# Key square sums by column groups, the clamped decay on VectorE, grams one block later, in a hybrid attention and delta-rule layer

**Profile.** The page is one execution under the profiler, slowest core; times in us unless marked ns, Lnnn a source line. Parts: engine busy times, 40 slices in busy tenths (PEclk is TensorE's granted clock), DMA queues, the critical chain, the costliest instruction groups (busy, mean ns, idle before and its releaser), DMA issues.

```text
span 367.3 us, 4660 instructions; the slowest of 8 cores (353.6 to 367.3 us)
## 1 busy us (share of the span) xinstructions
PE 316.0 (86%) x1898; PEld 189.2 (52%) x1898; DVE 147.1 (40%) x278; ACT 133.6 (36%) x259; POOL 60.9 (17%) x36
## 2 busy tenths in 40 slices
PE   2788797993999999999936999999959889999953
PEld 0137675682967866555616657677822223333210
DVE  2654415325056567988784001467650011000001
ACT  3823435897235575343453413414410001000001
POOL 1463222222022202222057200000100000000000
PEclk9899999999579999999985599999988999999998
DMA  7993999643022337657448226355999999999980
GB/s 170 308 348 130 239 253 290 223 172 138 35 89 95 161 114 288 252 215 286 162 121 273 96 86 259 130 214 191 314 319 327 355 336 338 352 342 345 329 342 31
DMA packets 14790, 83.27 MB, mean 227 GB/s; under 512 B 2576, under 2 KB 2864, under 8 KB 6448
## 3 DMA queue, kind: packets, MB, share of 16 engines
q1 hardware_dynamic: 12672, 79.96, 63.3%
q10 hardware_dynamic: 2096, 3.01, 3.3%
HBM read 82.69 MB, written 0.28 MB: 226 GB/s over the span
## 4 chain that ended last, share of the span: by engine, by line
PE 61%; DMA 14%; DVE 13%; ACT 8%; issue 2%; ACTq 1%; SPq 1%; DVEq 0%
PE ps L443 20%; PE ps L400 16%; DMA arena<-w_own 9%; PE ps L455 4%; DVE arena L1161 4%; DMA arena<-x_t 3%; ACT arena L850 3%; DMA scr_g<-arena 2%; PE ps L514 2%; PE ps L520 2%; PE ps L709 2%; PE ps L699 1%; ACT arena L835 1%; PE ps L529 1%; PE ps L638 1%
## 5 line engine op out<-in xcount | busy, mean ns | idle before, releaser
L443 PE MATMUL ps<-arena 128*64 128x512 f32 x376 | 88.4, 601 | 5.9 <-DMA arena<-w_own 5.0
L400 PE MATMUL ps<-h_hi,w_hi 128*128 128x512 f32 x128 | 53.5, 418 | 6.8 <-DVE arena L1161 4.8
L356 POOL TENSOR_TENSOR w_lo<-arena,w_hi 128x1024 fp32r<-128x1024 f32 x16 | 38.1, 2381 | 122.8 <-ACT w_hi L823 122.8
L443 PEld LDWEIGHTS ps<-arena 128*64 128x64 f32 x376 | 24.9, 137 | 53.3 <-issue 44.8
L400 PE MATMUL ps<-h_lo,w_hi 128*128 128x512 f32 x128 | 51.2, 400 | 0.0
L400 PE MATMUL ps<-h_hi,w_lo 128*128 128x512 f32 x128 | 51.2, 400 | 0.0
L1161 DVE SCALAR_TENSOR_TENSOR arena<-ps,arena 128x511 f32<-128x511 f32 (+2 forms) x48 | 35.9, 749 | 26.9 <-ACT arena L835 25.7
L400 PEld LDWEIGHTS ps<-h_hi,w_hi 128*128 128x128 f32 x128 | 24.6, 192 | 20.9 <-issue 12.8
L400 PEld LDWEIGHTS ps<-h_hi,w_lo 128*128 128x128 f32 x128 | 24.7, 193 | 5.6
L400 PEld LDWEIGHTS ps<-h_lo,w_hi 128*128 128x128 f32 x128 | 24.7, 193 | 4.8 <-issue 0.2
L835 ACT ACTIVATE arena<-ps,arena 128x512 f32<-128x512 f32 x16 | 10.9, 684 | 38.7 <-DVE ps L1150 38.6
(11 more groups left out here) (207 smaller groups left out, 408.3 us busy)
## 6 DMA issues: line engine op xcount, KB each, us to landing
arena<-w_own SPq DMA_DIRECT2D x56, 1024.0 KB, 11.1
late<-w_own SPq DMA_DIRECT2D x9, 1024.0 KB, 19.5
arena<-w_kv SPq DMA_DIRECT2D x16, 512.0 KB, 6.0
arena<-x_t SPq DMA_DIRECT2D x4, 512.0 KB, 9.4
arena<-scr_g ACTq DMA_DIRECT2D x4, 512.0 KB, 8.8
late<-row_params SPq DMA_DIRECT2D x1, 768.0 KB, 12.5
arena<-consts ACTq DMA_DIRECT2D x1, 424.0 KB, 9.4
arena<-x_own SPq DMA_DIRECT2D x1, 256.0 KB, 5.3
```

The source lines that it names most:

```text
L356: pool.tensor_tensor(w_lo[:, b % RK, :], raw[:, b % RK, :], w_hi[:, b % RK, :].bitcast(F32), ALU.subtract).then_inc(w_ok, 1)
L400: m = pe.matmul(out_ap, lhs[a], rhs[b], start=first and n == 0, stop=last and n == 2)
L443: m = pe.matmul(ps[64 * half:64 * half + 64, ACC_BANK[name], :], lhs(k), w[:, kk, 512 * half:512 * half + 512], start=k == 0, stop=k == to ...
```

**Starting point.**

- time, median of 3 runs: 367.63 us (365.32 to 369.86)
- the profiled execution: its time: 369.11 us
- its span on the slowest core: 367.3 us (353.6 to 367.3 over the cores)
- TensorE busy: 316.0 us, 86%
- VectorE busy: 147.1 us, 40%
- ScalarE busy: 133.6 us, 36%
- GpSimd busy: 60.9 us, 17%
- HBM read: 82.69 MB

**Computes.**

```python
dqkv = jax.nn.silu(causal_short_conv(dqkv, conv_w))          # 4 taps
dq, dk, dv = split(dqkv); dq, dk = l2_normalize(dq), l2_normalize(dk)
beta = sigmoid(db);  g = -exp(a_log) * softplus(da + dt_bias)
G = cumsum(chunks(g))
decay = exp(where(causal, G[..., :, None] - G[..., None, :], -inf))
kk = einsum('bnhcd,bnhmd->bnhcm', kc, kc)                      # the grams
L = where(strict, beta[..., None] * kk * decay, 0)
rhs = concat([vc * beta, kc * (beta * exp(G))])
sol = triangular_solve(L, rhs, lower=True, unit_diagonal=True) # the substitution
# then a recurrence over the chunks: v_new = u - w @ state; state = g_last * state + kd^T v_new
```

**Modification.** The clamped differences of the decay move from ScalarE (Relu with a bias) to VectorE (subtract, then maximum with 0). The sums of the squared keys over their features, before 32 products with one moving column each, become two times four products of 512 columns with 32 rows of output (one head in each of four column groups), a copy of the result to SBUF by ScalarE, and four small products with a constant that picks one row of each group; the key scales are then made for four heads at once. The grams of each pair stand about one block later in TensorE's order; the own slots, dz and gate, move with them. Convolutions 11 to 14 lie inside the substitution instead of 10 to 14. The diagonal blocks are written in another layout (one ScalarE instruction for two heads), which the transpose behind them reads with a stride. Two PSUM banks of the W products are swapped.

```diff
@@ TensorE
                 if p:
                     pe.wait_ge(l_ok, p)
-                else:
-                    pe.wait_ge(sp_dve, 2)
...
-                pe.wait_ge(ksq_ok, 2 * p + 2)
-                for hh in range(2):
-                    for t in range(NB):
-                        c = 64 + 8 * t + 2 * p + hh
-                        m = pe.matmul(ps[:, 7, c:c + 1], ksq[:, 2 * p + hh, P * t:P * t + P], ones[:, 0:1], start=False,
-                                      stop=True, skip_group_check=True)
                 m.then_inc(gram_mm, 1)
 
+            def key_square_rows(hg):
+
+                pe.wait_ge(ksq_ok, 4 * hg + 4)
+                for i in range(4):
+                    m = pe.matmul(ps[32 * i:32 * i + 32, 2, :], ones[:, 0:B32], ksq[:, 4 * hg + i, :], start=True, stop=True)
+                m.then_inc(ksr_mm, 1)
+
+            def key_square_cols(hg):
+
+                pe.wait_ge(ksr_ok, hg + 1)
+                for t in range(NB):
+                    c = 64 + 8 * t + 4 * hg
+                    m = pe.matmul(ps[:, 7, c:c + 4], ks_rows[:, P * t:P * t + P], cst["pick"], start=False, stop=True,
+                                  skip_group_check=True)
+                m.then_inc(kss_mm, 1)
...
             kv_block(4)
             own_slot("aq", 0)
+            pe.wait_ge(sq_ok, 1)
+            key_square_rows(0)
+            own_slot("aq", 1)
             kv_block(5)
-            own_slot("aq", 1)
+            pe.wait_ge(sp_dve, 2)
+            key_square_cols(0)
+            own_slot("aq", 2)
             kv_block(6)
-            grams(0)
-            own_slot("aq", 2)
-            kv_block(7, range(0, 4))
-            grams(1)
-            kv_block(7, range(4, KT))
             own_slot("aq", 3)
...
-            kv_block(8)
-            grams(2)
+            kv_block(7)
             own_slot("ga", 0)
+            grams(0)
+            own_slot("ga", 1)
             pe.wait_ge(kat_ok, 3)
...
+            kv_block(8)
+            pe.wait_ge(qat_ok, 1)
+            key_square_rows(1)
+            grams(1)
+            own_slot("ga", 2)
+            key_square_cols(1)
             kv_block(9)
-            grams(3)
-            own_slot("ga", 1)
+            grams(2)
+            own_slot("ga", 3)
             value_rows(0)
             kv_block(10)
-            own_slot("ga", 2)
+            grams(3)
+            own_slot("gd", 0)
             value_rows(1)
-            own_slot("ga", 3)
+            kv_block(11)
+            own_slot("gd", 1)
+            value_rows(2)
             scores()
-            kv_block(11)
...
             kv_block(15)
+            own_slot("dz", 2)
+            value_rows(6)
             own_slot("dz", 3)
-            value_rows(6)
@@ ScalarE
-            def clamped(t):
-                act.wait_ge(e_in[t], 16)
-                act.wait_ge(gc_ok, 2)
-                for h in range(NH):
-                    m = act.activation(lmat[:, t, h, :], lmat[:, t, h, :], ACT.Relu, bias=g_neg[:, 8 * t + h:8 * t + h + 1])
-                m.then_inc(earg_ok, 1)
...
-                    for hh in range(2):
-                        m = act.activation(l_diag[rows].rearrange("p j (t h) -> p t j h", t=NB)[:, :, :, 2 * p + hh],
-                                           lmat[rows, :, 2 * p + hh, rows], ACT.Copy)
+                    m = act.activation(l_diag[rows].rearrange("p (t h) j -> p t h j", t=NB)[:, :, 2 * p:2 * p + 2, :],
+                                       lmat[rows, :, 2 * p:2 * p + 2, rows], ACT.Copy)
...
-            clamped(0)
-            clamped(1)
             tap0(5)
             hi(7)
-            clamped(2)
             silu(5)
+            act.wait_ge(ksr_mm, 1)
+            act.activation(ks_rows, ps[:, 2, :], ACT.Copy).then_inc(ksr_ok, 1)
             square(5)
-            clamped(3)
...
-            for t in range(NB):
-                decay(t)
+            decay(0)
+            decay(1)
             tap0(6)
             hi(8)
+            decay(2)
+            decay(3)
             silu(6)
...
@@ VectorE
+            def differences(t):
+
+                dve.wait_ge(e_in[t], 16)
+                for h in range(NH):
+                    m = dve.tensor_scalar(lmat[:, t, h, :], lmat[:, t, h, :], G[:, 8 * t + h:8 * t + h + 1], 0.0,
+                                          ALU.subtract, ALU.max)
+                m.then_inc(earg_ok, 1)
...
+            differences(0)
+            differences(1)
             conv(6)
+            differences(2)
+            differences(3)
+            key_scales(0)
+            conv(7)
             scores_l(0)
-            conv(7)
+            conv(8)
             scores_l(1)
-            conv(8)
+            key_scales(1)
...
+            conv(9)
             scores_l(2)
-            conv(9)
+            conv(10)
             scores_l(3)
...
-            dve.transpose(flat("sub", D), flat("sub", D, 2 * D)).then_inc(lb_ok, 1)
+            dve.transpose(l_blk, l_diag.rearrange("p q j -> p j q")).then_inc(lb_ok, 1)
...
             for n in range(4):
-                norm(10 + n)
+                norm(11 + n)
                 substitute(3 + 6 * n)
-                taps(10 + n)
+                taps(11 + n)
                 for j in range(4 + 6 * n, 9 + 6 * n):
                     substitute(j)
-            norm(14)
-            substitute(27)
-            taps(14)
-            for j in range(28, B32 - 1):
+            for j in range(27, B32 - 1):
                 substitute(j)
```

More of the change, by code:

```diff
@@ L45 @@
 for _n, _w in (("ident", P), ("tri", P), ("later", P), ("mask_a", C), ("tri_own", P), ("fold", P),
-               ("sum32", 16), ("key_mask", P)):
+               ("sum32", 16), ("pick", 4), ("key_mask", P)):
     CONSTS[_n] = (N_CONST, _w)
@@ L151, in build @@
         l_blk, x_blk, t_blk = (flat("sub", D, D * i).rearrange("p (i j) -> p i j", i=B32) for i in range(3))
-        l_diag = flat("sub", D, 2 * D).rearrange("p (j q) -> p j q", j=B32)
+        l_diag = flat("sub", D, 2 * D).rearrange("p (q j) -> p q j", q=B32)
         xt_diag = flat("sub", D).rearrange("p (q n) -> p q n", q=B32)
@@ L161, in build @@
         sq_rows = flat("vtmp", S)
+        ks_rows = flat("yt", S)
         qT = grid("qt", NH, C)
@@ L234, in build @@
         own_in = [sem(f"own_in{i}") for i in range(RING_SIZE)]
-        (init_ok, xsq_a, xsq_v, ss_mm, sq_ok, sq_mm, lnx_ok, rstd_ok, wbd_ok, hhi_ok, hlo_ok, own_ok, bd_mm, bd_ok, bdt_mm,
+        (init_ok, xsq_a, xsq_v, ss_mm, sq_ok, sq_mm, rstd_ok, wbd_ok, hhi_ok, hlo_ok, own_ok, bd_mm, bd_ok, bdt_mm,
          sp_dve, sp_act, g_ok, gc_mm, gr_ok, gc_ok, gexp_ok) = map(sem, [
-             "init_ok", "xsq_a", "xsq_v", "ss_mm", "sq_ok", "sq_mm", "lnx_ok", "rstd_ok", "wbd_ok", "hhi_ok", "hlo_ok",
+             "init_ok", "xsq_a", "xsq_v", "ss_mm", "sq_ok", "sq_mm", "rstd_ok", "wbd_ok", "hhi_ok", "hlo_ok",
              "own_ok", "bd_mm", "bd_ok", "bdt_mm", "sp_dve", "sp_act", "g_ok", "gc_mm", "gr_ok", "gc_ok", "gexp_ok"])
@@ L242, in build @@
             sem, ["whi_ok", "w_ok", "kv_mm", "normed", "tap0_ok", "tap", "conv_ok", "silu_ok", "vtr_mm", "vt_ok"])
-        (earg_ok, e_ok, ksq_ok, gram_mm, sc_dve, l_ok, ld_ok, rs_ok, vcol_ok,
+        (earg_ok, e_ok, ksq_ok, ksr_mm, ksr_ok, kss_mm, gram_mm, sc_dve, l_ok, ld_ok, rs_ok, vcol_ok,
          xz_ok, lb_ok, sub_a, sub_b, xd_ok, tt0_ok, pl_ok, z_mm, z_ok, u_mm, u_ok, wb_mm, wb_ok, z6_mm, z6_ok, u6_mm,
          u6_ok, ktr_mm, tk_ok) = map(sem, [
-             "earg_ok", "e_ok", "ksq_ok", "gram_mm", "sc_dve", "l_ok",
+             "earg_ok", "e_ok", "ksq_ok", "ksr_mm", "ksr_ok", "kss_mm", "gram_mm", "sc_dve", "l_ok",
              "ld_ok", "rs_ok", "vcol_ok", "xz_ok", "lb_ok", "sub_a", "sub_b", "xd_ok", "tt0_ok",
@@ L515, in grams @@
                                       start=t == 0, stop=True, skip_group_check=True)
-                pe.wait_ge(ksq_ok, 2 * p + 2)
-                for hh in range(2):
-                    for t in range(NB):
-                        c = 64 + 8 * t + 2 * p + hh
-                        m = pe.matmul(ps[:, 7, c:c + 1], ksq[:, 2 * p + hh, P * t:P * t + P], ones[:, 0:1], start=False,
-                                      stop=True, skip_group_check=True)
-                m.then_inc(gram_mm, 1)
+                m.then_inc(gram_mm, 1)
+            def key_square_rows(hg):
[10 more added lines that the diff above has]
+                m.then_inc(kss_mm, 1)
             def value_rows(v):
                 pe.wait_ge(silu_ok, NH + v + 1)
-                pe.wait_ge(*((vt_ok, v) if v else (qat_ok, 1)))
+                pe.wait_ge(*((vt_ok, v) if v else (ksr_ok, 2)))
                 for t in range(NB):
@@ L546, in _ @@
             own_slot("aq", 0)
+            pe.wait_ge(sq_ok, 1)
+            key_square_rows(0)
+            own_slot("aq", 1)
             kv_block(5)
-            own_slot("aq", 1)
+            pe.wait_ge(sp_dve, 2)
+            key_square_cols(0)
+            own_slot("aq", 2)
             kv_block(6)
-            grams(0)
```

(125 more changed lines are left out.)

**Outcome.** The edit cost 2.7% of the run time.

The changed kernel takes 376.81 us (median of 4 runs, 375.18 to 378.96) against 366.77 us before (4 runs, 365.32 to 369.86): ratio 1.0266, 95% interval 1.0178 to 1.0353. It is slower by 10 us; the interval leaves open whether by more or less than 2%.

The account below looks back on a forecast made before the run. TensorE was taken as the bound between roughly 60 and 195 us. About 4 us of lead (0.8 waiting, 3.2 squares), less the later substitution, gave 3 us net: 364.5 us, range 358.5 to 370.

Parts of the forecast that it names:

- The old wait of 5.8 us in front of the second pair's grams: TensorE's wait ending with ScalarE's clamped decay, exponentials and first scores; clamp on VectorE and later grams should remove it.
- The square sums: Key square sums on TensorE: some 8.2 us for four pairs before, 3 to 4 us expected in the new form.
- TensorE would wait 5.0 us at the first column sums: Behind kv block 5: TensorE waits 5.0 us, since ScalarE copies the rows only after that block's SiLU.
- The slow stretch: Low-clock work expected behind the new column-sum wait; some 6 us lost, as before over grams, squares and half a block.
- 4 us of lead: TensorE's remaining gain before the substitution: about 4 us, 0.8 of waiting and 3.2 of squares.
- 3 us net: Gain expected after the later substitution takes back some of the lead: 3 us, passed on to the end in full.
- its way to a slower kernel (371 us): New wait, low clock and later substitution add up to 371 us; slower by over 2% was given 0.06.
- Moving the clamp to VectorE frees ScalarE: Clamp of the decay goes to VectorE, said to have room there; part of removing the 5.8 us wait.
- The later begin of the substitution takes back some: Last scores, and with them the substitution, come one block later, costing part of the lead; one convolution fewer lies inside.
- What is lost ahead of the substitution passes to the end: Time won before the substitution reaches the end in full, as the weight stream waits for ring places freed earlier.

**Why the prediction was wrong.**

The main cause of the slowdown is two new waits of TensorE on ScalarE, each followed by work at the low clock: 5.1 us at the first column sums of the key squares, and 7.2 us at three own slots (the products of the core's own rows, which fill one accumulator bank in PSUM in turn). With both taken out, by copies placed earlier and column sums placed one block later, and all else as changed, the kernel took 357.2 us against 376.8, and was faster than before by 2.6% (ratio 0.9743). "The stretch" below is the part of the span from the products of beta and decay to `z32`, the first product behind the substitution.

- *The old wait of 5.8 us in front of the second pair's grams would vanish.* Right: the changed kernel has none there.
- *The square sums would cost 3 to 4 us instead of 8.2.* Right but for the clock: 0.99 us twice for the rows, 1.84 and 0.98 us for the columns, 4.8 in all, and 3.8 where no slow clock lies on them.
- *TensorE would wait 5.0 us at the first column sums and run slowly behind, with some 6 us lost.* Right in mechanism: it waited 5.1 us, as ScalarE copies the row sums only after block 5's convolution and SiLU. The slow stretch was smaller than forecast, 2.4 us (1.42 at the own slot, 1.0 at the sums); the block behind it took 5.70 us, its full speed. With these sums moved one block later the stretch fell by 7.6 us.
- *What is left is 4 us of lead, and 3 us net reach the end.* This is the step that failed: the sum left out a term. Own slots ga 0, gd 0 and dz 0, the first that fill the accumulator bank anew, waited 4.4, 1.2 and 1.6 us for ScalarE's copies that empty it; behind the first, TensorE ran slowly again (3.68 us for 1.87, 2.93 for 1.98). The change puts ga 0 right behind block 7, 5.9 us after the last slot of aq where it was 9.2 us, and the copy of aq, 0.1 us behind that slot before, began 9.6 us behind it. With the three copies moved ahead the stretch fell by 9.1 us, with that of aq alone by 6.2. The prediction looked at which product waits for which convolution or score, and not at who frees the bank that the next own slot starts to fill; its way to a slower kernel (371 us) did not name this either. With this one term taken out, and the wait at the column sums left in, the stretch was 4.4 us shorter than before, and the kernel took 366.3 us. That this lies near the 3 us net and the forecast of 364.5 us is in part luck, since the slow stretch alone was 3.6 us smaller than forecast.
- *Moving the clamp to VectorE frees ScalarE.* Half right: ScalarE was busy for 120.6 us instead of 133.6, but it works in program order. Its decays 2 and 3 now wait for 4.2 us of clamps that stand behind convolution 6 on VectorE, and the copy of aq, though it stands one first tap earlier than before, stands behind these decays. With the last two clamps ahead of that convolution, and their decays with them, the wait of 4.4 us went without any copy being moved, and the kernel took 368.0 us.
- *The later begin of the substitution takes back some.* In the changed kernel it began 11.7 us later and lasted 6.9 us less. The later place in the order is not the cause: with the waits out it began 4.4 us earlier than before, in the same order. With grams, scores and convolutions put back one block it began 12.4 us earlier than in the changed kernel and lasted 10.6 us longer, and the kernel took 374.3 us; but own slot gd 0 then waited 4.6 us for the bank, so what the order is worth by itself stays open.
- *What is lost ahead of the substitution passes to the end.* Right: the stretch from `z32` to the end had medians of 170 to 172 us in all eight kernels.

The sum for the stretch: with the waits out the change is worth 12.4 us (166.5 before, 154.1), 4.4 by an earlier substitution and 8.0 by a shorter one, which holds one convolution fewer and, on the slowest core, spared the 5.1 us that VectorE waited there for blocks before. The waits with their slow clock cost 17.1; 4.7 us more remain. The measured difference of 10 us is larger. In the profiled executions 3.1 us of it lie in the start and 1.2 us behind `z32`; the start does the same work in both kernels and varied by core from 22 to 32 us, so whether the change lengthens it was not settled. The times with the waits out, in part or in all, also fell by 1.4 to 3.1 us more than the stretch, and that too is not explained.

**What to carry to other kernels.**

When products are moved earlier on TensorE, list for each one not only its operands but also who empties the PSUM bank that it starts to fill, and where that copy stands in the emptying engine's program order: an instruction that is cheap itself can stand behind one that waits for a third engine. Moving work to an idle engine shortens the first engine's busy time, but puts a wait into its stream at the place where the result is read; put the moved work ahead of what the receiving engine would wait for next. An earlier begin of a long serial stage gains little when the stage contains work that another engine delivers late: here 1.8 of 12.4 us were left of it.

**What the hardware showed that was not expected.**

The cost of an idle stretch was not the same each time, not even in one kernel. In the kernel before TensorE waited 5.7 to 6.1 us for the scores on every core. On five cores the low clock then lay on the grams (3.75 us for 1.78), on the squares (3.20 us for 1.68) and on the half block behind (12 products in 5.11 to 5.33 us for 2.75 to 2.87); on the other three it lay on the grams, and on 0.2 us of the squares at most, and these are the three with the short stretch to `z32`, 162.3 to 163.1 us against 166.2 to 169.7. The prediction had read its 6 us on one of the five. After 5.1 us in the changed kernel only the column sums and one own slot were slow, and after 4.4 us one own slot and part or none of one set of grams (1.98 to 3.00 us by core). With the order put back a wait of 2.6 us was followed by a slow own slot on three of eight cores (3.30 to 3.43 us) and by none on the other five (1.94 us). Waits of 1.2 and 1.6 us left no slow instruction behind them (the own slots took 1.94 us). A price read behind one wait on one core is one draw from a range, here from nothing to some 6 us.

A switch of ScalarE's function table cost 1.30 us in the changed kernel: from the end of the last decay at 99.99 us to the begin of the SiLU at 101.29 us, with a load of 1.28 us between. The Trainium skill, "ScalarE: Activation LUTs", What ACT_TABLE_LOAD costs, gives 1283 ns for the load, with which the trace agrees, and 2.66 us for the whole switch with a drain; here the whole switch took 1.30 us, and the measurement decides for this place.
